# Mixers: an inverse begun from a transposed product, new places for banks and for the next tile's work

### Which function is being tuned?

```python
kk = heads(kr * rwkv_k_k)
kk = kk / jnp.maximum(jnp.sqrt(jnp.sum(kk * kk, axis=-1, keepdims=True)), 1e-12)
kr = kr * (1.0 + (a - 1.0) * rwkv_k_a)
...
# a = -kk, b = kk * a4
def step(S, inp):
    rt, wt, kt, vt, at, bt = inp
    sa = jnp.einsum('bhvk,bhk->bhv', S, at)
    S = S * wt[:, :, None, :] + sa[..., None] * bt[:, :, None, :] + vt[..., None] * kt[:, :, None, :]
    y = jnp.einsum('bhvk,bhk->bhv', S, rt)
    return S, y
```

### What was edited?

What it does:

- `products` makes three sorts of product of a and b instead of one: the transposed one first (into banks 0 and 1), then the one with a and r (banks 4 and 5), then a plain one (banks 2 and 3). VectorE's `roots` masks the first level of the transposed and of the plain one straight from PSUM and adds the identity: both seeds. ScalarE copies the whole plain product unmasked to `M4` (`other_half`).
- TensorE's `first` (identity products) is gone. At level 1 the masked X gets the identity added, so the level's products start the sums in PSUM by themselves.
- Inverse and transposed inverse of group g lie in two banks (`home` and the next one) instead of in two halves of one.
- The products with the values (`x0`) are issued within level 2, between the X products of each group.
- The work on the next tile stands in other places of each engine's order; the turned LoRA operands are copied by ScalarE instead of VectorE. The decay products come before the scan, the chunk sums and the gate product within it. On VectorE the bonus sum comes after level 5 instead of after level 1, and the operands of the next tile before the first state update instead of after it.

VectorE (`lev[:, LEVELS]` is a new mask, that of level 0 transposed; every `i64` is the 64x64 identity on both halves):

```diff
         LAST = [LEVELS - 1, LEVELS_S - 1]
         S_ = lambda n: sem("mx_" + n)
 
-        x_before = lambda i, l, g: 2 * (LEVELS - 1) * i + 2 * (l - 1) + g
-        t_before = lambda i, l, g: 2 * LEVELS * i + 2 * l + g
+        before = lambda i, l, g: 2 * (LEVELS - 1) * i + 2 * (l - 1) + g
+        home = lambda i, g: 2 if g == 0 else 4 if i < NT else 6
...
                 def decay(j):
                     v.wait_ge(S_("z_tanh"), j + 1)
+                    if j >= 1:
+                        v.wait_ge(S_("bonus"), j)
                     lk(v.scalar_tensor_tensor(t1[:], sg[:, 1, :], -1.0, V_["rwkv_k_a"], ALU.add, ALU.mult))
...
                 def operands(j):
                     st = stage[:, j % 2]
-                    v.wait_ge(S_("decays"), j + 1)
+                    v.wait_ge(S_("exps"), j + 1)
                     v.scalar_tensor_tensor(st[:, A_], kk[:], -2.0, ex[:, 2], ALU.mult, ALU.mult)
...
                 def turn_evict(i):
-                    for n, t in ((1, B_), (3, K_)):
-                        v.wait_ge(S_("turned"), 4 * i + n + 1)
-                        v.tensor_copy(TQ[:, t].rearrange("p m t -> p (m t)"), PS[:, n, :]).then_inc(S_("TQ_dve"), 1)
-
-                def masked(i, n):
-                    v.wait_ge(S_("products"), 4 * i + n + 1)
-                    v.tensor_tensor(M4[:, n // 2, n % 2].rearrange("p m x t -> p m (x t)"), PS[:, 4 + n, :].rearrange("p (m t) -> p m t", m=HP),
-                                    mset[:, kind(i), IN_CHUNK, :].unsqueeze(1).to_broadcast([P, HP, P]), ALU.mult).then_inc(S_("masked"), 1)
-
-                def first(i):
-                    v.wait_ge(S_("masked"), 4 * i + 2)
-                    lk(v.tensor_tensor(X[:], M4[:, 0, :, :, 0, :], lev[:, 0, :].unsqueeze(1).unsqueeze(1).to_broadcast([P, PR, HP, CH]), ALU.mult))
-                    v.tensor_tensor(TTT[:, :, 0], X[:], i64[:].unsqueeze(1).unsqueeze(1).to_broadcast([P, PR, HP, CH]), ALU.add).then_inc(S_("TT_first"), 1)
+                    v.wait_ge(S_("turned"), 4 * i + 2)
+                    v.tensor_copy(TQ[:, B_].rearrange("p m t -> p (m t)"), PS[:, 1, :]).then_inc(S_("B_copied"), 1)
+
+                def roots(i):
+                    r_mask = mset[:, kind(i), IN_CHUNK, CH:P]
+                    a_r = PS[:, 4:6, :].rearrange("p q (m x t) -> p q m x t", m=HP, x=2)
+                    v.wait_ge(S_("At_done"), i + 1)
+                    lk(v.tensor_tensor(TTT[:, :, 1], by_head(PS[:, 0:2, 0:HP * CH]), each(lev[:, LEVELS]), ALU.mult))
+                    v.tensor_tensor(TTT[:, :, 1], TTT[:, :, 1], each(i64[:]), ALU.add).then_inc(S_("root_t"), 1)
+                    v.wait_ge(S_("AR_done"), i + 1)
+                    lk(v.tensor_tensor(TTT[:, :, 0], a_r[:, :, :, 0], each(lev[:, 0]), ALU.mult))
+                    v.tensor_tensor(M4[:, 0, :, :, 1, :], a_r[:, :, :, 1], each(r_mask), ALU.mult).then_inc(S_("R_masked"), 1)
+                    v.tensor_tensor(TTT[:, :, 0], TTT[:, :, 0], each(i64[:]), ALU.add).then_inc(S_("root"), 1)
+
+                def masked(i, q):
+                    v.wait_ge(S_("K_done"), 2 * i + q + 1)
+                    v.tensor_tensor(M4[:, 1, q].rearrange("p m x t -> p m (x t)"), PS[:, 6 + q, :].rearrange("p (m t) -> p m t", m=HP),
+                                    mset[:, kind(i), IN_CHUNK, :].unsqueeze(1).to_broadcast([P, HP, P]), ALU.mult).then_inc(S_("K_masked"), 1)
 
                 def level(i, l):
+                    of_heads = lambda ap: ap.unsqueeze(1).to_broadcast([P, HP, CH])
                     for g in range(PR):
-                        v.wait_ge(S_("X_done"), x_before(i, l, g) + 1)
-                        v.tensor_tensor(X[:, g], PS[:, g, 0:HP * CH].rearrange("p (m t) -> p m t", m=HP),
-                                        lev[:, l, :].unsqueeze(1).to_broadcast([P, HP, CH]), ALU.mult).then_inc(S_("X_ready"), 1)
+                        v.wait_ge(S_("X_done"), before(i, l, g) + 1)
+                        ins = v.tensor_tensor(X[:, g], PS[:, g, 0:HP * CH].rearrange("p (m t) -> p m t", m=HP), of_heads(lev[:, l, :]), ALU.mult)
+                        if l == 1:
+                            lk(ins)
+                            ins = v.tensor_tensor(X[:, g], X[:, g], of_heads(i64[:]), ALU.add)
+                        ins.then_inc(S_("X_ready"), 1)
 
                 def state(i, c):
                     n = 2 * i + c
                     v.wait_ge(S_("U_products"), n + 1)
                     lk(v.tensor_tensor(Ut[:], U[:, n % 3], PS[:, c, 0:HP * WN].rearrange("p (m n) -> p m n", m=HP), ALU.add))
+                    v.wait_ge(S_("rates_summed"), i + 1)
                     v.tensor_tensor(U[:, (n + 1) % 3], Ut[:], over(pc[:, i % 2, :, c], WN), ALU.mult).then_inc(S_("U_ready"), 1)
 
                 def y_center(i):
...
                 def pair(i):
                     j = i + 1
                     turn_evict(i)
+                    roots(i)
+                    level(i, 1)
                     masked(i, 0)
                     masked(i, 1)
-                    first(i)
-                    masked(i, 2)
-                    masked(i, 3)
+                    keys(j)
+                    level(i, 2)
                     if i >= 1:
                         y_center(i - 1)
-                    level(i, 1)
-                    bonus_sum(i)
-                    level(i, 2)
                     ret_gate(i)
-                    keys(j)
                     level(i, 3)
+                    key_sum(j)
                     ret_sum(i)
+                    level(i, 4)
+                    rates(j)
                     if i >= 1:
                         y_sum(i - 1)
-                    turned_lora(j)
-                    level(i, 4)
-                    key_sum(j)
-                    rates(j)
                     level(i, 5)
-                    att_mask(j)
+                    bonus_sum(i)
                     key_norm(j)
                     decay(j)
+                    att_mask(j)
                     ret_out(i)
+                    operands(j)
+                    state(i, 0)
                     if i >= 1:
                         y_out(i - 1)
-                    state(i, 0)
-                    operands(j)
                     state(i, 1)
 
                 v.memset(U[:, 0], 0.0)
                 v.memset(S[:], 0.0).then_inc(S_("init"), 1)
```

ScalarE:

```diff
+                def turned_lora(j):
+                    act.wait_ge(S_("loraT"), j + 1)
+                    act.copy(loT[:], PS[:, 7, 0:P])
+                    act.activation(hgT[:], PS[:, 7, P:2 * P], ACT.Copy, scale=0.5, bias=0.5).then_inc(S_("loraT_ready"), 1)
...
-                def decays(j):
+                def exps(j):
                     k = kind(j)
                     act.wait_ge(S_("L_done"), j + 1)
                     if j >= 1:
                         act.wait_ge(S_("operands"), j)
+                    act.activation(ex[:, 2], PS[:, 5, :], ACT.Exp, bias=dbias[:, k, 2:3])
+                    act.activation(ex[:, 1], PS[:, 4, :], ACT.Exp, bias=dbias[:, k, 1:2], scale=-1.0)
+                    act.activation(ex[:, 0], PS[:, 4, :], ACT.Exp, bias=dbias[:, k, 0:1]).then_inc(S_("exps"), 1)
+
+                def chunk_decays(j):
+                    k = kind(j)
+                    nch = DB if k else 2
+                    act.wait_ge(S_("sums_done"), j + 1)
                     if j >= 2:
                         act.wait_ge(S_("U_ready"), 2 * (j - 1))
-                    nch = DB if k else 2
-                    act.activation(ex[:, 2], PS[:, 4, :], ACT.Exp, bias=dbias[:, k, 2:3])
-                    act.activation(ex[:, 1], PS[:, 7, :], ACT.Exp, bias=dbias[:, k, 1:2], scale=-1.0)
-                    act.activation(ex[:, 0], PS[:, 7, :], ACT.Exp, bias=dbias[:, k, 0:1])
-                    if k:
-                        act.activation(ex[:, 3], PS[:, 6, :], ACT.Exp, bias=dbias[:, k, 4:5])
-                    act.activation(pc[:, j % 2, :, 0:nch], PS[:, 5, 0:HP * nch].rearrange("p (m c) -> p m c", m=HP), ACT.Exp,
-                                   bias=dbias[:, k, 3:4]).then_inc(S_("decays"), 1)
+                    act.activation(pc[:, j % 2, :, 0:nch], PS[:, 7, 0:HP * nch].rearrange("p (m c) -> p m c", m=HP), ACT.Exp,
+                                   bias=dbias[:, k, 3:4]).then_inc(S_("rates_summed"), 1)
+
+                def after_decay(j):
+                    act.wait_ge(S_("after_done"), 1)
+                    act.activation(ex[:, 3], PS[:, 6, :], ACT.Exp, bias=dbias[:, 1, 4:5]).then_inc(S_("after"), 1)
...
                 def turn_evict(i):
-                    for n, t in ((0, A_), (2, R_)):
+                    for n, t in ((0, A_), (2, R_), (3, K_)):
                         act.wait_ge(S_("turned"), 4 * i + n + 1)
-                        act.copy(TQ[:, t].rearrange("p m t -> p (m t)"), PS[:, n, :]).then_inc(S_("TQ_act"), 1)
-
-                def first(i):
-                    for g in range(PR):
-                        act.wait_ge(S_("D_done"), t_before(i, 0, g) + 1)
```

(186 more changed lines are left out.)

42 lines of the change are left out of this document (21 added, 21 removed).

### Where does the old version spend its time?

One profiled execution on the slowest core, in us unless ns is written; L12 is line 12 of the kernel. 1 busy time (PEld: TensorE's weight loads), 2 busy tenths in 40 slices (PEclk: granted clock), 3 DMA queues, 4 the chain that ended last, 5 costly groups with the idle time before them and its releaser, 6 DMA issues.

```text
span 1931.3 us, 35705 instructions
## 1 busy us (share of the span) xinstructions
PE 1774.5 (92%) x14904; PEld 1479.3 (77%) x14904; DVE 1181.6 (61%) x1338; ACT 825.7 (43%) x944; POOL 345.7 (18%) x305
## 2 busy tenths in 40 slices
PE   7999998888888896789999999978999999999995
PEld 7999886777777775668788888756888888888882
DVE  4543111676777665642433333368999999999994
ACT  5111221433334331430212122126888788788863
POOL 1332001233333342000000000001221222122105
PEclk9999998999999987799999999978999999999997
DMA  7756336022332302855300110769999999999988
GB/s 284 238 194 200 127 86 183 31 76 77 110 110 76 87 16 65 313 211 199 120 33 33 44 55 33 288 265 348 420 418 414 417 411 416 412 419 412 414 337 289
DMA packets 110086, 419.06 MB, mean 217 GB/s; under 512 B 23876, under 2 KB 42376, under 8 KB 81032
## 3 DMA queue, kind: packets, MB, share of 16 engines
q1 hardware_dynamic: 97704, 373.69, 51.2%
q0 software_dynamic: 7072, 25.69, 3.5%
q10 hardware_dynamic: 5184, 17.82, 2.3%
HBM read 350.19 MB, written 75.36 MB: 220 GB/s over the span
## 4 chain that ended last, share of the span: by engine, by line
PE 50%; DVE 3%; DMA 3%; ACT 2%; issue 1%; SPq 0%; POOLq 0%; POOL 0%; DVEq 0%; ACTq 0%
PE banks L2628 27%; PE banks L2158 5%; PE banks L2162 4%; PE banks L2161 4%; PE banks L2154 2%; PE banks L2247 2%; PE banks L2235 2%; PE banks L2503 1%; DMA at_slots<-cache_mem_v 1%; PE banks L2508 1%; PE banks L2258 1%; PE banks L2160 1%; DMA at_ring<-w_out 1%; DMA at_ring<-w_mq 0%; DMA ex_raw<-w_e_gate 0%
## 5 line engine op out<-in xcount | busy, mean ns | idle before, releaser
L2751 DVE TENSOR_TENSOR ex_wd_lo<-ex_raw,ex_wd_hi 128x2048 fp32r<-128x2048 f32 x62 | 141.9, 2290 | 34.6 <-ACT ex_wd_hi L2927 34.6
L2751 DVE TENSOR_TENSOR ex_wg_lo<-ex_raw,ex_wg_hi 128x2048 fp32r<-128x2048 f32 x66 | 148.3, 2284 | 3.9 <-ACT ex_wg_hi L2927 2.2
L2751 DVE TENSOR_TENSOR ex_wu_lo<-ex_raw,ex_wu_hi 128x2048 fp32r<-128x2048 f32 x64 | 143.4, 2280 | 0.0
L2927 ACT CAST ex_wd_hi<-ex_raw 128x2048 fp32r<-128x2048 f32 x62 | 118.6, 1915 | 44.4 <-PE banks L2628 26.4
L2927 ACT CAST ex_wu_hi<-ex_raw 128x2048 fp32r<-128x2048 f32 x64 | 122.5, 1915 | 30.7 <-PE banks L2628 30.3
L2927 ACT CAST ex_wg_hi<-ex_raw 128x2048 fp32r<-128x2048 f32 x64 | 122.5, 1914 | 9.8 <-DMA ex_raw<-w_e_gate 3.3
L527 PE MATMUL banks<-pj_w_hi,pj_x_hi 128*128 128x448 f32 (+1 forms) x288 | 110.0, 382 | 11.4 <-DVE pj_x_lo L358 11.4
L527 PE MATMUL banks<-pj_w_lo,pj_x_hi 128*128 128x448 f32 (+1 forms) x288 | 109.8, 381 | 0.0
L2588 POOL COPY ex_idx<-moe_slot_tok 128x1 int32 x30 | 37.3, 1242 | 389.4 <-PE banks L2503 384.5
L2628 PE MATMUL banks<-ex_wg_hi,ex_x_hi 128*128 128x512 f32 x256 | 101.2, 395 | 2.8 <-issue 2.3
L2628 PE MATMUL banks<-ex_wu_hi,ex_x_hi 128*128 128x512 f32 x256 | 102.7, 401 | 0.0
(11 more groups left out here) (468 smaller groups left out, 4557.4 us busy)
## 6 DMA issues: line engine op xcount, KB each, us to landing
ex_raw<-w_e_gate SPq DMA_DIRECT2D x64, 1024.0 KB, 8.2
ex_raw<-w_e_up SPq DMA_DIRECT2D x64, 1024.0 KB, 7.5
ex_raw<-w_e_down SPq DMA_DIRECT2D x64, 1024.0 KB, 7.4
blocks<-ex_y ACTq DMA_DIRECT2D x32, 512.0 KB, 7.7
mx_pin<-proj SPq DMA_DIRECT2D x8, 1664.0 KB, 7.1
h<-at_h SPq DMA_DIRECT2D x18, 512.0 KB, 2.7
at_slots<-cache_mem_k SPq DMA_DIRECT2D x8, 1024.0 KB, 11.8
at_slots<-cache_mem_v SPq DMA_DIRECT2D x8, 1024.0 KB, 12.5
```

Of the source, the lines that this page charges most:

```text
L2751: v.tensor_tensor(w_lo(w), raw[:, j], as_f32(w_hi(w)), ALU.subtract).then_inc(S_("w_split"), 1)
L2927: act.copy(w_hi(home(j, n)), raw[:, j]).then_inc(S_("w_high"), 1)
```

### How fast was the old version?

| | us |
|---|---|
| median of 3 runs | 1931.11 (1930.05 to 1938.38) |
| profiled execution | 1933.17, span 1931.3 |
| TensorE busy, whole span | 1774.5 (92%) |
| VectorE busy | 1181.6 (61%) |
| ScalarE busy | 825.7 (43%) |
| GpSimd busy | 345.7 (18%) |
| TensorE busy in the mixers' prompt tiles, 350 to 729 us of the span | 332.02 of 379.00, mean granted clock 0.93 |

### What happened to the run time?

Run time went up by 1.0%.

The changed kernel takes 1952.82 us (median of 4 runs, 1948.45 to 1961.69), the kernel before in the same runs 1930.58 us (1929.67 to 1938.38). The ratio is 1.0104, with a 95% interval of 1.0077 to 1.0131: slower, where 1919 us and faster had been forecast. The profiled execution took 1948.45 us, its span is 1946.6 us.

A forecast was written before the change was run, and what follows sets the result against it. TensorE was taken as nearly full between its waits, so one tile's chain decides: -2.3 - 0.9 + 1.8 = -1.4 us a tile, -11 us over eight, sample tile about -1 us; 1931 - 12 = 1919 us, range 1898 to 1933.

The forecast's parts named there:

- The start of a tile: Before the tail: 2.3 us a tile from dropped identity products and seed wait, 0.9 us from ending the LoRA copy wait.
- TensorE's level-1 sums: Start of a tile: level-1 products can start some 3.5 us earlier; values' first products moving into level 2 cost 1.2 us.
- The tail: From level-5 mask to first state update: VectorE's 7.65 us becomes 9.5 us, so the tail grows by 1.8 us a tile.
- The count of 14 VectorE operations: Tail, ahead of the first state update: 14 VectorE operations at 0.68 us each, 9.5 us.
- 1.4 had been said: Whole prompt tile: -2.3 - 0.9 + 1.8 = -1.4 us a tile, -11 us over eight tiles.
- may move with it: TensorE's wait moves from a tile's start to its tail, and the low clock may follow; no size given.
- The prediction's own other way: Tail: longer VectorE queue costs 4 us a tile, clock drops in the scan, time near 1937 us; no separate chance given.

### Why was the prediction wrong?

The prediction said 1919 us (1898 to 1933): a gain of 3.2 us in the first part of each tile, a loss of 1.8 us in its tail (the stretch behind level 5). Measured: 1952.8 us against 1930.6. **The main cause, as far as a run prices one: VectorE's chain in the tail got 4.5 us longer instead of 1.8, mostly because GpSimd now works beside it, and TensorE waits for it in the scan and then runs at the low clock. With GpSimd's terms held back, and nothing else changed, the kernel took 1941.3 us.** The second cause is late instructions: TensorE stalls for them for 14.4 us in the prompt tiles instead of 1.2 us. Two tiles of equal granted clock (0.92), taken from the end of the B copy to the next one's, show the parts.

- **The start of a tile, forecast 2.3 + 0.9 us shorter: right in direction, and larger.** The identity products and the 2.0 us wait for the seed are gone. From the end of the B copy to the end of the level-5 mask it took 598.54 - 571.17 = 27.4 us before and 605.40 - 583.77 = 21.6 us after, 5.7 us less. TensorE's level-1 sums start 4.9 us earlier, not 3.5 (the forecast's own terms, 9.7 less 1.9, 3.5 and 1, give 3.3); some of the rest is work (the retention scores) that moved behind level 5.
- **The tail, forecast 1.8 us longer: this term failed.** From the end of the level-5 mask to the first state update it took 7.65 us before and 617.57 - 605.40 = 12.2 us after, 4.5 us more. The count of 14 VectorE operations was right; the price of 0.68 us each wasn't. Moving the bonus sum behind level 5, and GpSimd's four output terms to the end of its order, made these terms start just then, and beside them the three decay operations took 1.53, 1.65 and 1.75 us: 2.9 us. The prediction priced each engine's queue on its own and never asked what GpSimd would be doing. Holding GpSimd's terms back until VectorE's operands are done, and nothing else, brought the changed kernel from 1952.8 to 1941.3 us; running the terms late in the kernel before brought that from 1933.7 to 1945.0 us. With the overlap undone the ratio to the kernel before fell from 1.0104 to 1.0041, about 12 of 20 us. Not all of the 12 us is VectorE's time: in the profiled execution 4.5 us of stalls went with it.
- **A tile at equal clock without a stall came out as forecast by luck:** 44.31 against 45.50 us, 1.2 us less where 1.4 had been said, but by two errors that cancel: 5.7 us gained instead of 3.2, 4.5 us lost instead of 1.8. At the clocks that the tiles really got, the four without a stall of over 0.3 us took 44.6 us, and the same tiles 44.4 us before.
- **The waits of TensorE were added up as if the clock didn't answer: this failed too.** In the eight prompt tiles its waits came to about 41 us before and 44 us after, so almost all of the 17.2 us that they took longer is busy time: 335.8 us instead of 321.2, at a mean granted clock of 0.88 instead of 0.94. More work isn't the reason: at 0.92 in both, a tile's busy time was 40.4 us before and 39.4 to 39.9 us after. The new wait for the retention mask, 2.3 us in every tile, sits in the scan; in the 8 us behind it the granted clock was 0.52 and 0.63 where it was 1.00 ahead. Two unread matmuls in that hole lifted it to 0.82 and 0.75, and to 0.94 over the prompt tiles, and the time was 1946.4 us instead of 1952.8 (their intervals overlap). The prediction said that the low clock "may move with it", and gave it no price.
- **A cost the prediction didn't have: TensorE's stalls at the start of tiles, late instructions.** In the changed kernel TensorE stands still for 14.4 us in the prompt tiles, 1.2 us before, with no releaser in the profile, the long ones early in tiles 1, 4 and 7. Every such stall, in the traces of both kernels and of all variants, lies at the same remainder in steps of 256 TensorE instructions and ends 1.2 to 1.6 us after an instruction transfer has landed. 9.3 of the 14.4 us go when TensorE is made to wait 1.2 us at the start of each tile, for the same time (1954.6 us). So the 2.0 us of the seed wait had hidden a part of the instruction supply, and taking the wait away did not give all of it back.

The prediction's own other way, a tail that costs 4 us a tile and drops the clock in the scan, came close to what happened in the tail (4.5 us, clock 0.52). It took the longer queue alone as the reason and ended at 1937 us, without the slowed operations and without the stalls.

The rows that would have told: GpSimd's time in the tail before (busy 0.00 there) beside the fact that the bonus sum is what its terms wait for, and VectorE operations of the kernel before that already ran slow beside GpSimd: the key product took 1.76 us beside the very same terms, and 0.87 us in the one made ahead of the first tile, where they don't run.

For the overlap, the Trainium skill's page "SBUF — State Buffer" (section "SBUF: two separate sides") says that VectorE and GpSimd share a pair of SBUF ports under an exclusive lock, which concerns, among others, VectorE operations with two SBUF inputs against GpSimd operations that read SBUF. The trace agrees as far as it goes: the decay operations, all of whose inputs lie in SBUF, went from 0.68 to 1.5 us and more, and the retention mask, which reads PSUM, stayed at 0.69 us with GpSimd busy. For the stalls, the Trainium skill's page "Runtime: NRT & Kernel Launch" (section "Instruction fetch mechanics") says that instructions are fetched in blocks of 16 KiB, 256 instructions, and that crossing a boundary is mostly hidden. The 256 instructions agree with the steps at which the stalls lie; "mostly hidden" held in the kernel before (1.2 us) and not after (14.4 us).

Why the supply is late just there can be read from the trace. In calm stretches an instruction transfer mostly starts within 1 us after TensorE has passed one of these places (392.02 after 391.99, 442.61 after 442.47, 415.58 after 414.94). In tiles 1, 4 and 7 of the changed kernel one of the places falls into the dense products at the start of the tile, while the row load and the zeroing keep the DMA engines nearly full, and the transfer starts 3.4, 3.7 and 8.5 us late. TensorE runs through the next 256 instructions faster than that. The kernel before has such delays too (442.68 after 439.39, 3.3 us), but there the next 256 instructions took 8.1 us. With the rows hardly loaded, the stall in tile 1, whose start then had no traffic, fell from 2.6 to 0.2 us, and 2.9 and 3.2 us were left in tiles 4 and 7, where the zeroing and the stores kept the DMA engines at 0.80.

What stays open: how much of the 20 us each cause holds alone. They share the clock, a stall is followed by the low clock as a wait is, and the filled hole, the undone overlap and the seed wait were not tried together. No run took the stalls away without adding a wait, so their 13 us aren't priced by a run.

### What carries over to other kernels?

When an operation is moved in one engine's queue, look up what it releases on the others, and price VectorE work that will stand beside GpSimd work with the duration of a row that already has such a neighbour; here that was 2.9 us a tile on the chain. A short wait of TensorE ahead of a dense run of small matmuls may be hiding something else, so count on only a part of it when you remove it. Where TensorE idles with no releaser, count its instructions between such places, and see whether bulk transfers run beside them; a dense run of small matmuls is a bad place for them. A hole in TensorE's work costs its length and also the clock of the microseconds behind it, so a sum of waits is not enough. Work of the next tile that is ready would be a better filler than unread matmuls; that wasn't tried here.

### What did the runs show of the hardware?

- VectorE operations of 128x512 float32 with two inputs in SBUF took 0.68 us alone and 1.5 to 1.8 us when GpSimd operations of the same size ran beside them all the time.
- TensorE stalled up to 7.2 us with nothing to wait for, always at the same place in steps of 256 instructions (128 float32 matmuls with their weight loads, where no others stand between), in a stretch where small matmuls follow each other at 23 ns (128 in 2.91 us):

```profile
489.02 2.91 PE L1142 MATMUL banks<-mx_TQ 64*64 64x64 f32 x128
```

```profile
683.69 0.90 PE L1142 MATMUL banks<-mx_TQ 64*64 64x128 f32 x10 [7.22 <-issue]
```

- The instruction queue shows the supply. In the kernel before, 350 to 729 us (queue: transfers, MB, share of the DMA engines):

```profile
q8 instruction: 58, 0.95, 1.0%
```

TensorE ran 7433 matmuls and 7435 weight loads there, about 256 instructions for each of the 58 transfers. In the changed kernel no transfer of this queue is recorded from 668 to 681 us; the next one landed at 682.34 us, and TensorE, which had stopped at 676.47 us, went on at 683.69 us. Afterwards they came 4 us apart (685, 689 us).
- The DMA engines were full in the stretch of the stall of 2.6 us in tile 1 (share 1.00, the last number but one), in which an instruction transfer started 3.4 us late:

```profile
397.00:402.90 5.90, 3.31 (x144) 3.05 (x138) 3.27 (x5) 1.06 (x2) 0.02 (x1) 1.00 1.00 390
```

- After a hole of 2.3 us the granted clock was near 0.5 for about 4 us, and 0.63 in the 4 us behind, before it was back at 1.00.
